# Hybrid decoder trunk on 8 cores: Strassen outputs stored from ScalarE's DMA queue, direct outputs staged in a buffer of their own

## The chip, the cores and the metric

One Trainium2 chip, all 8 cores, one launch. The time of a run is the device time of the slowest core in microseconds. Each core works for itself: it holds the tokens that its own share of the output needs, and nothing is sent between cores.

## The reference

One layer of a decoder, for a prompt of 2048 tokens (width 1024) and a group of 8 samples of 4 tokens. What matters here is its first step:

```python
h = rmsnorm(x, w['norm1_g'])
proj = jnp.einsum('nld,dc->nlc', h, w['w_in'])
qa, ka, va, qb, kb, vb, zc = jnp.split(proj, IN_SPLITS, axis=-1)
```

The columns of `proj` feed a sliding-window attention (A), a dilated attention (B) and a recurrent mixer (C). Their outputs go through `w_out`, a residual add, an MLP and a last norm. All values are float32.

## The kernel before

The function `project` computes `proj` in the first 390 us or so; attention, the recurrent mixer and the output stage follow, each from `project`'s outputs in DRAM. Matmuls are made from a high and a low part of each operand (`passes`: high by high, high by low, low by high), and the parts are made on the chip: ScalarE copies the high part, VectorE subtracts for the low one.

`project` has three parts. The value columns come first, token tile by token tile. Then 10 column blocks are made for all tokens by **Strassen passes**, and last 10 blocks for the late tokens alone by **direct passes**.

Strassen passes: the tokens are in 3 chunks of 684 columns (two halves of 342), the blocks in 5 pairs, so there are 15 passes q = 0 to 14 (`NPS`), chunk `q // 5`. A pass makes 7 products of 12 matmuls each, in a ring of 6 PSUM banks. ScalarE copies the first product into the staging buffer (`snap`, L659) and VectorE adds the others to it (`join`, L802; 7 joins a pass, the last in `join_3`). The staging buffer `stage` holds two passes of four 342-column quarters. The weights of a pass are loaded by `load_wa` (L335); GpSimd makes four sums of them (`sums`, L542 to L547); ScalarE makes the high parts (`high_a` L630, `high_s` L635) and VectorE the low ones (L792, L797). When a chunk ends, the next chunk's seven operands are made in the same way: `high_h` (L650) on ScalarE, `low_h` (L785) on VectorE. Operands 0 to 4 are made in the chunk's last pass, 5 and 6 in the next chunk's first pass, after the old chunk's products have released their places. TensorE waits for each operand ahead of the product that reads it.

The results are stored by SyncE: `store(q)` waits for all 7 joins of pass q and issues 2 to 8 DMAs (`pieces_of`: a block goes whole to `projT`, or cut in 256-token segments to `zseg`). A semaphore of each half of the staging buffer (`f_stored`) counts them; `snap` and the first join of pass q + 2 wait for it.

Direct passes q = 15 to 19: two blocks each, 24 matmuls of 388 columns a block. Weights go through ScalarE (`direct_high_w`, L674) and VectorE (`direct_low_w`, L840), three buffers in turn; ScalarE evicts each block to the staging buffer (`direct_evict`, L682), in the same halves as before, and SyncE stores it (`store_direct`, L361). `direct_evict` waits for the stores that last used its half: for q = 15 and 16 those of Strassen passes 13 and 14, after that those of direct pass q - 2.

The order of each engine's queue is written out by hand. On SyncE, for each q: the weight load of pass q + 2 (from pass 14 on, of q + 3), in q = 16 also 8 loads for the attention stage (`ahead.load`, L976), then the store of pass q - 1, then at a chunk's first pass the load of the next chunk's rows (`load_h`, L344). On ScalarE, a Strassen pass q is:

```python
high_a(q + 1)            # weights of the next pass
snap(q)
if begun: high_h(begun, 5); high_h(begun, 6)   # q = 5, 10
if edge: high_h(edge, 0)                       # q = 4, 9
high_s(q + 1)            # waits for GpSimd's sums
if edge: high_h(edge, 1 to 4)
```

On VectorE, at a chunk's first pass: `join_4(q - 1)`, `join_3(q - 1)`, `low_h(begun, 5)`, `low_h(begun, 6)`, and then the joins and low parts of pass q. On ScalarE, a direct pass q is `direct_high_w(q + 1)`, then two `direct_evict`.

The buffer `more` holds three operands of the later chunks ahead of their split; nothing in the direct part uses it.

Of the kernel before, what the change touches and what calls it, by code (L numbers as in the profile page):

```python
# [42 lines left out]
NL = T - LATE  # L43
WB = 10
K0, ZK, ZR = 0, 3, 6
ZSEG = 256
# [60 lines left out]
CHUNKS = [(0, 342), (684, 342), (1368, 342), (LATE, NL // 2)]  # L107
NC = 342
# [8 lines left out]
NJ = 7  # L117
NPR = len(PRODUCTS)
PART = KH * NC
PP = WB // 2  # L120
NPS = EARLY_CHUNKS * PP
NPQ = NPS + PP
# [6 lines left out]
def project(nc, outer, ahead, x_tile, x_new, x_chunk, x_last, g1, ones, ident, w_fm, w_v, projT, zseg, lateT, vtok):  # L129
# [9 lines left out]
    with ExitStack() as ctx:  # L139
# [81 lines left out]
        direct_w_low = s.sem(n_("direct_w_low"))  # L221
        direct_done = s.sem(n_("direct_done"))
        direct_out = s.sem(n_("direct_out"))
        block = ctx.enter_context(nc.Block())

        place = lambda of, j: (HIGH_PLACE[j] if of is hh else j) * PART
# [26 lines left out]
        pieces = lambda of, i: of[:, place(of, ORDER[i]):place(of, ORDER[i]) + 2 * NL].rearrange("p (k t) -> p k t", k=2)  # L253
        direct_h = lambda of, k: pieces(of, k // 2)[:, k % 2, :]
        direct_bank = lambda u: bank[(6 + u) % len(bank)][:, 0:NL]
        direct_stage = lambda q, f: stage[:, q % 2 * 4 * NC + f * NL:q % 2 * 4 * NC + (f + 1) * NL]

        def direct_w(of, f, k):
            at = (DIRECT_BLOCKS[f][k // KH] * KH + k % KH) * P
# [9 lines left out]
        def pieces_of(q):  # L269
            c, i = divmod(q, PP)  # L270
            if c == EARLY_CHUNKS:
                return [None, None]
            c0, c1 = CHUNKS[c][0], CHUNKS[c][0] + 2 * NC
            out = []
            for f in range(2):
                if 2 * i + f < ZK:
                    out.append((f, 2 * i + f, None, c0, c1))
                    continue
                for seg in range(SEQ // ZSEG):
                    lo, hi = max(c0, ZSEG * seg - 1), min(c1, ZSEG * (seg + 1))  # L280
                    if lo < hi:
                        out.append((f, 2 * i + f, seg, lo, hi))
                if c1 == T:
                    out.append((f, 2 * i + f, None, SEQ - 1, T))
            return out
# [16 lines left out]
        def _(sp):  # L302
# [41 lines left out]
                    sp.dma_start(both(c)[:, ks, :], of[:, ks, :]).then_inc(h_in[h], 16)  # L344


            def store(q):
                c0 = CHUNKS[q // PP][0]
                sp.wait_ge(joined, NJ * (q + 1))
                for f, block_, seg, lo, hi in pieces_of(q):  # L350
                    at = (q % 2 * 4 + 2 * f) * NC - c0
                    to = (projT[block_, :, lo:hi] if seg is None else
                          zseg[seg, :, block_ - ZK, lo - ZSEG * seg + 1:hi - ZSEG * seg + 1])
                    sp.dma_start(to, stage[:, at + lo:at + hi]).then_inc(f_stored[q % 2], 16)


            def store_direct(q):
                for f in range(2):
                    u = 2 * (q - NPS) + f
                    sp.wait_ge(direct_out, u + 1)  # L360
                    sp.dma_start(lateT[u], direct_stage(q, f)).then_inc(f_stored[q % 2], 16)  # L361

            sp.dma_start(g[:, :], g1).then_inc(g_in, 16)
            load_beside(0)
# [22 lines left out]
            for q in range(NPQ):  # L387
                if 1 <= q <= NPS - 1:
                    load_wa(q + 2)
                if NPS - 1 <= q <= NPS + 1:  # L390
                    load_wa(q + 3)
                if q == NPS + 1:
                    ahead.load(sp)
                if q > NPS:
                    store_direct(q - 1)
                elif q:
                    store(q - 1)
                if q % PP == 0 and q // PP + 1 < len(CHUNKS):
                    load_h(q // PP + 1)
            store_direct(NPQ - 1)  # L400
            for i in range(2):
                sp.wait_ge(v_stored[i], 16 * ((NT + 1 - i) // 2))
                sp.wait_ge(f_stored[i], sent(NPQ + i))

        def passes(pe, out, wh_, wl_, mh, ml, first, last):
            pe.matmul(out, wh_, mh, start=first, stop=False)  # L406
# [168 lines left out]
        def _(act):  # L575
# [83 lines left out]
                act.activation(keep(q, 0, n), pbank(q, P1, n), ACT.Copy).then_inc(kept, 1)  # L659


            def direct_high_h(i):
                act.wait_ge(p_done, NPR * (NPS - 1) + i + 1)
                act.wait_ge(normed, KC * len(CHUNKS))
                act.activation(pieces(hh, i), both(EARLY_CHUNKS)[:, 2 * i:2 * i + 2, :], ACT.Copy).then_inc(direct_h_high, 1)
# [11 lines left out]
            def direct_evict(q, f):  # L677
                u = 2 * (q - NPS) + f
                act.wait_ge(direct_done, u + 1)
                if f == 0:  # L680
                    act.wait_ge(f_stored[q % 2], sent(q))
                act.activation(direct_stage(q, f), direct_bank(u), ACT.Copy).then_inc(direct_out, 1)  # L682

            act.wait_ge(g_in, 16)
# [27 lines left out]
            for q in range(NPS):  # L712
                edge = (q + 1) // PP if (q + 1) % PP == 0 and q + 1 < NPS else 0
                begun = q // PP if q % PP == 0 else 0
                if q + 1 < NPS:
                    high_a(q + 1)
                else:
                    direct_high_w(NPS)
                snap(q)
                if begun:  # L720
                    high_h(begun, 5)
                    high_h(begun, 6)
                if edge:
                    high_h(edge, 0)
                if q + 1 < NPS:
                    high_s(q + 1)
                if edge:
                    for i in (1, 2, 3, 4):
                        high_h(edge, i)
            for i in range(KC // 2):  # L730
                direct_high_h(i)
            for q in range(NPS, NPQ):
                if q + 1 < NPQ:
                    direct_high_w(q + 1)
                for f in range(2):
                    direct_evict(q, f)

# [2737 lines left out]
```

## Time and profile before

| | us |
|---|---|
| median of 3 runs | 1066.54 |
| the runs | 1066.54, 1061.61, 1069.31 |
| the profiled execution | 1063.68 |
| its span, slowest core (core 5) | 1061.8 |
| spans of the 8 cores | 1046.8 to 1061.8 |

The profile is of one execution. The span is the time from the first to the last instruction of a core; the execution's own time has some 2 us around it. The engines are PE (TensorE), DVE (VectorE), ACT (ScalarE), POOL (GpSimd) and SP (SyncE); SPq is SyncE's queue. In a timeline a row is a start, a duration, the engine and the line, what is written from what, how many instructions were merged, and in brackets how long the engine had been idle and what ended that. Starts and ends of neighbours overlap by about 0.1 us.

### The profile page before, as it was taken

Reading aid. Unit: us, or ns where it says so; the run is one execution under the profiler, and the core shown is the slowest. Engines: PE = TensorE matmul, PEld = TensorE weight load, DVE = VectorE, ACT = ScalarE, POOL = GpSimd, SP = SyncE. Lnnn points to the kernel's source line nnn. Section 1 sums busy time; section 2 is a strip of 40 time slices with the busy share of each in tenths; the row PEclk is TensorE's granted clock in tenths of the full one; section 3 lists DMA queues with packets and bytes.
Section 4 is the critical chain, followed back from the end, with each engine's and each line's share of the span. In section 5 each row is a group of like instructions: output and inputs, shape, how many; then the busy total and the mean of one; then the engine's idle time right before and its main releaser. Section 6 shows DMA issues by size and latency. Waiting matters only on the chain. (4 is left out here: it accounts for less than half of the span.)

```text
span 1061.8 us, 27220 instructions; the slowest of 8 cores (1046.8 to 1061.8 us)
## 1 busy us (share of the span) xinstructions
PE 894.4 (84%) x11465; PEld 816.9 (77%) x11465; DVE 627.6 (59%) x1004; ACT 455.9 (43%) x768; POOL 365.4 (34%) x448
## 2 busy tenths in 40 slices
PE   3788998998999795777667889797887799999996
PEld 3787798897899782445456777677886799999995
DVE  2479567986977114433776677686233676664443
ACT  4656422522523214521676556564221444443341
POOL 2777349559640002101264752374300012220000
PEclk9999999999999896887577999899889899999998
DMA  9253453484469935731103122212132246565552
GB/s 269 101 152 95 139 177 111 105 225 130 106 184 146 173 113 163 210 71 35 54 14 92 28 59 59 71 16 36 20 58 91 80 159 182 183 189 180 179 172 89
DMA packets 100360, 125.22 MB, mean 118 GB/s; under 512 B 54696, under 2 KB 82156, under 8 KB 96400
## 3 DMA queue, kind: packets, MB, share of 16 engines
q1 hardware_dynamic: 100240, 123.49, 42.7%
q8 instruction: 91, 1.49, 0.6%
q14 instruction: 29, 0.24, 0.1%
HBM read 103.29 MB, written 20.16 MB: 116 GB/s over the span
## 5 line engine op out<-in xcount | busy, mean ns | idle before, releaser
L406 PE MATMUL p_bank<-p_hh,p_wh 128*128 128x342 f32 (+1 forms) x500 | 165.1, 330 | 20.9 <-DVE p_wsl L840 7.0
L407 PE MATMUL p_bank<-p_hl,p_wh 128*128 128x342 f32 (+1 forms) x500 | 162.3, 325 | 0.0
L406 PEld LDWEIGHTS p_bank<-p_hh,p_wh 128*128 128x128 f32 x500 | 95.3, 191 | 27.2 <-DVE p_wsl L797 9.0
L3286 DVE TENSOR_TENSOR l_first_w_low<-l_first_w,l_wh 128x1024 fp32r<-128x1024 f32 x54 | 66.5, 1233 | 63.1 <-ACT l_wh L3235 63.1
L407 PEld LDWEIGHTS p_bank<-p_hl,p_wh 128*128 128x128 f32 x500 | 95.6, 191 | 0.0
L3235 ACT ACTIVATE l_wh<-l_first_w 128x1024 fp32r<-128x1024 f32 x54 | 57.1, 1058 | 65.8 <-DMA l_first_w<-w_late 59.9
L408 PE MATMUL p_bank<-p_hh,p_wsl 128*128 128x342 f32 (+1 forms) x256 | 82.5, 322 | 0.0
L3357 POOL TENSOR_TENSOR l_u<-l_u 128x260 f32<-128x260 f32 x32 | 24.2, 757 | 165.4 <-DVE l_u L3310 165.4
L408 PE MATMUL p_bank<-p_hh,p_wal 128*128 128x342 f32 (+1 forms) x244 | 79.8, 327 | 0.0
L3206 PE MATMUL l_bank<-l_u_high,l_wh 128*128 128x260 f32 x256 | 73.6, 288 | 0.0
L3206 PE MATMUL l_bank<-l_h_high,l_wh 128*128 128x260 f32 x256 | 72.5, 283 | 0.6 <-DVE l_h_low L3300 0.6
L3207 PE MATMUL l_bank<-l_h_low,l_wh 128*128 128x260 f32 x256 | 72.1, 282 | 0.0
L3207 PE MATMUL l_bank<-l_u_low,l_wh 128*128 128x260 f32 x256 | 72.1, 282 | 0.0
L406 PE MATMUL p_bank<-p_wvh,p_xh 128*128 128x384 f32 (+2 forms) x136 | 50.9, 374 | 17.5 <-DVE p_xl L751 17.5
L560 POOL TENSOR_TENSOR p_squares<-p_squares 128x512 f32<-128x512 f32 (+3 forms) x34 | 45.2, 1328 | 39.4 <-ACT p_squares L599 38.1
L792 DVE TENSOR_TENSOR p_wal<-p_war,p_wh 128x1536 fp32r<-128x1536 f32 x15 | 31.6, 2103 | 43.0 <-POOL p_wsr L547 37.9
L802 DVE TENSOR_TENSOR p_stage<-p_stage,p_bank 128x342 f32<-128x342 f32 x105 | 50.1, 505 | 8.5 <-PE p_bank L408 6.9
L3208 PE MATMUL l_bank<-l_u_high,l_first_w_low 128*128 128x260 f32 x192 | 54.2, 283 | 0.0
L3208 PE MATMUL l_bank<-l_h_high,l_first_w_low 128*128 128x260 f32 x192 | 54.2, 282 | 0.0
L542 POOL TENSOR_TENSOR p_wsr<-p_war 128x512 f32<-128x512 f32 x15 | 28.0, 1864 | 72.8 <-PE p_bank L408 72.8
L635 ACT ACTIVATE p_wh<-p_wsr 128x2048 fp32r<-128x2048 f32 x15 | 28.8, 1923 | 53.5 <-POOL p_wsr L547 53.5
L407 PE MATMUL p_bank<-p_wvl,p_xh 128*128 128x384 f32 (+2 forms) x136 | 49.1, 361 | 0.0
(430 smaller groups left out, 2583.6 us busy)
## 6 DMA issues: line engine op xcount, KB each, us to landing
l_first_w<-w_late SPq DMA_DIRECT2D x54, 512.0 KB, 3.8
p_war<-w_fm SPq DMA_DIRECT2D x19, 1024.0 KB, 7.6
l_wr<-w_late SPq DMA_DIRECT2D x18, 512.0 KB, 3.8
cp_z<-zseg SPq DMA_DIRECT2D x7, 899.5 KB, 5.3
p_rows<-x_chunk SPq DMA_DIRECT2D x4, 1368.0 KB, 9.7
zseg<-p_stage SPq DMA_DIRECT2D x35, 128.5 KB
p_xr<-x_tile SPq DMA_DIRECT2D x8, 512.0 KB, 4.2
out_projT<-p_stage SPq DMA_DIRECT2D x9, 342.0 KB
```

The source lines that it names most:

```text
L406: pe.matmul(out, wh_, mh, start=first, stop=False)
L407: pe.matmul(out, wh_, ml, start=False, stop=False)
L408: return pe.matmul(out, wl_, mh, start=False, stop=last)
L560: pool.tensor_tensor(to[:, 0:k, 0:n], squares[:, 0:k, 0:n], squares[:, k:2 * k, 0:n], ALU.add).then_inc(folded, 1)
L635: act.activation(wslot(wh[q % 2], S1, 4), ws[q % 2][0][:, :], ACT.Copy).then_inc(w_high, 1)
L792: dve.tensor_tensor(low, raw, wslot(wh[q % 2], A11, 3).bitcast(F32), ALU.subtract).then_inc(w_low, 1)
L802: dve.tensor_tensor(keep(q, to, n), keep(q, of, n), pbank(q, p, n), ALU.add).then_inc(joined, 1)
L3206: pe.matmul(out(n), w, high[:, k0 + k, :], start=(first and k == 0), stop=False)
L3207: pe.matmul(out(n), w, low[:, k0 + k, :], start=False, stop=False)
L3208: mm = pe.matmul(out(n), v, high[:, k0 + k, :], start=False, stop=(last and k == UNIT_K - 1))
L3235: act.activation(wh[u % NH][:, :, :], wr[u % NR], ACT.Copy).then_inc(w_high, 1)
L3286: dve.tensor_tensor(wl[u % NR], wr[u % NR], wh[u % NH][:, :, :].bitcast(F32), ALU.subtract).then_inc(w_low, 1)
```

## The change

SyncE no longer issues `store(q)`. ScalarE does, at two kinds of places: in Strassen pass q it stores pass q - 1 after its snapshot, and pass 14's store stands in the first direct pass, between `direct_high_w(16)` and the first eviction. The store still waits for all joins of its pass. The direct outputs go to `more`, two passes of two blocks, with a semaphore pair of their own (`d_stored`); an eviction waits only for the direct stores of pass q - 2, so those of q = 15 and 16 wait for no store. SyncE still issues the direct stores.

```diff
--- before.py
+++ after.py
@@ -221,6 +221,7 @@
         direct_w_low = s.sem(n_("direct_w_low"))
         direct_done = s.sem(n_("direct_done"))
         direct_out = s.sem(n_("direct_out"))
+        d_stored = [s.sem(n_(f"d_stored{i}")) for i in range(2)]
         block = ctx.enter_context(nc.Block())
 
         place = lambda of, j: (HIGH_PLACE[j] if of is hh else j) * PART
@@ -253,7 +254,7 @@
         pieces = lambda of, i: of[:, place(of, ORDER[i]):place(of, ORDER[i]) + 2 * NL].rearrange("p (k t) -> p k t", k=2)
         direct_h = lambda of, k: pieces(of, k // 2)[:, k % 2, :]
         direct_bank = lambda u: bank[(6 + u) % len(bank)][:, 0:NL]
-        direct_stage = lambda q, f: stage[:, q % 2 * 4 * NC + f * NL:q % 2 * 4 * NC + (f + 1) * NL]
+        direct_stage = lambda q, f: more[:, (q % 2 * 2 + f) * NL:(q % 2 * 2 + f + 1) * NL]
 
         def direct_w(of, f, k):
             at = (DIRECT_BLOCKS[f][k // KH] * KH + k % KH) * P
@@ -344,21 +345,11 @@
                     sp.dma_start(both(c)[:, ks, :], of[:, ks, :]).then_inc(h_in[h], 16)
 
 
-            def store(q):
-                c0 = CHUNKS[q // PP][0]
-                sp.wait_ge(joined, NJ * (q + 1))
-                for f, block_, seg, lo, hi in pieces_of(q):
-                    at = (q % 2 * 4 + 2 * f) * NC - c0
-                    to = (projT[block_, :, lo:hi] if seg is None else
-                          zseg[seg, :, block_ - ZK, lo - ZSEG * seg + 1:hi - ZSEG * seg + 1])
-                    sp.dma_start(to, stage[:, at + lo:at + hi]).then_inc(f_stored[q % 2], 16)
-
-
             def store_direct(q):
                 for f in range(2):
                     u = 2 * (q - NPS) + f
                     sp.wait_ge(direct_out, u + 1)
-                    sp.dma_start(lateT[u], direct_stage(q, f)).then_inc(f_stored[q % 2], 16)
+                    sp.dma_start(lateT[u], direct_stage(q, f)).then_inc(d_stored[q % 2], 16)
 
             sp.dma_start(g[:, :], g1).then_inc(g_in, 16)
             load_beside(0)
@@ -393,14 +384,13 @@
                     ahead.load(sp)
                 if q > NPS:
                     store_direct(q - 1)
-                elif q:
-                    store(q - 1)
                 if q % PP == 0 and q // PP + 1 < len(CHUNKS):
                     load_h(q // PP + 1)
             store_direct(NPQ - 1)
             for i in range(2):
                 sp.wait_ge(v_stored[i], 16 * ((NT + 1 - i) // 2))
-                sp.wait_ge(f_stored[i], sent(NPQ + i))
+                sp.wait_ge(f_stored[(NPS + i) % 2], sent(NPS + i))
+                sp.wait_ge(d_stored[(NPS + i) % 2], 32 * ((PP + 1 - i) // 2))
 
         def passes(pe, out, wh_, wl_, mh, ml, first, last):
             pe.matmul(out, wh_, mh, start=first, stop=False)
@@ -659,6 +649,16 @@
                 act.activation(keep(q, 0, n), pbank(q, P1, n), ACT.Copy).then_inc(kept, 1)
 
 
+            def store(q):
+                c0 = CHUNKS[q // PP][0]
+                act.wait_ge(joined, NJ * (q + 1))
+                for f, block_, seg, lo, hi in pieces_of(q):
+                    at = (q % 2 * 4 + 2 * f) * NC - c0
+                    to = (projT[block_, :, lo:hi] if seg is None else
+                          zseg[seg, :, block_ - ZK, lo - ZSEG * seg + 1:hi - ZSEG * seg + 1])
+                    act.dma_start(to, stage[:, at + lo:at + hi]).then_inc(f_stored[q % 2], 16)
+
+
             def direct_high_h(i):
                 act.wait_ge(p_done, NPR * (NPS - 1) + i + 1)
                 act.wait_ge(normed, KC * len(CHUNKS))
@@ -677,8 +677,8 @@
             def direct_evict(q, f):
                 u = 2 * (q - NPS) + f
                 act.wait_ge(direct_done, u + 1)
-                if f == 0:
-                    act.wait_ge(f_stored[q % 2], sent(q))
+                if f == 0 and q - NPS >= 2:
+                    act.wait_ge(d_stored[q % 2], 32 * ((q - NPS) // 2))
                 act.activation(direct_stage(q, f), direct_bank(u), ACT.Copy).then_inc(direct_out, 1)
 
             act.wait_ge(g_in, 16)
@@ -717,6 +717,8 @@
                 else:
                     direct_high_w(NPS)
                 snap(q)
+                if q:
+                    store(q - 1)
                 if begun:
                     high_h(begun, 5)
                     high_h(begun, 6)
@@ -732,6 +734,8 @@
             for q in range(NPS, NPQ):
                 if q + 1 < NPQ:
                     direct_high_w(q + 1)
+                if q == NPS:
+                    store(NPS - 1)
                 for f in range(2):
                     direct_evict(q, f)
```

## Rows read from the trace of the kernel before

**Rows 1.** The page's first line: span and instructions of the profiled core (core 5).
```profile
span 1061.8 us, 27220 instructions; the slowest of 8 cores (1046.8 to 1061.8 us)
```
**Rows 2.** Busy time by stretch, core 5: per engine, granted clock, DMA share, GB/s.
```profile
118.00:340.00 222.00, 206.59 (x1271) 200.51 (x1272) 167.99 (x181) 79.47 (x73) 124.34 (x66) 0.99 0.59 155
...
215.00:225.00 10.00, 10.00 (x66) 10.00 (x65) 7.15 (x8) 2.51 (x2) 3.17 (x4) 1.00 0.99 332
...
340.00:392.00 52.00, 44.76 (x243) 44.03 (x242) 10.80 (x7) 11.68 (x14) 0.00 (x0) 0.93 0.70 142
```
**Rows 3.** TensorE's waits, 118 to 400 us: who, total, times, longest.
```profile
PE p_bank L406 <- DVE p_wsl L840: 7.0, 1, 7.0
...
PE p_bank L406 <- DVE p_hl L785: 0.4, 2, 0.2
```
**Rows 4.** ScalarE's waits in the same stretch.
```profile
ACT p_wh L635 <- POOL p_wsr L547: 53.5, 11, 8.7
...
ACT p_stage L682 <- DMA out_projT<-p_stage: 23.4, 2, 16.9
...
ACT p_stage L659 <- DMA out_projT<-p_stage: 12.5, 3, 7.4
```
**Rows 5.** Line 354, SyncE's Strassen stores to zseg: ns min/median/max.
```profile
L354 SPq DMA_DIRECT2D zseg<-p_stage x70: 319/442/1622, 152.5 to 345.3; - x70
```
**Rows 6.** SyncE's timeline: start, us, line, operation, count.
```profile
204.57 2.76 SPq L354 DMA_DIRECT2D zseg<-p_stage  x6
...
260.48 3.71 SPq L354 DMA_DIRECT2D zseg<-p_stage  x8
...
280.55 3.69 SPq L354 DMA_DIRECT2D zseg<-p_stage  x8
...
361.38 31.14 SPq L361 DMA_DIRECT2D out_lateT<-p_stage  x10
```
**Rows 7.** ScalarE's timeline, core 5, at the chunk starts and ends.
```profile
196.46 1.05 ACT L650 ACTIVATE p_hh<-p_more 128x1026 fp32r<-128x1026 f32 x1
...
197.41 1.71 ACT L650 ACTIVATE p_hh<-p_rows 128x342 fp32r<-128x342 f32 x2
...
263.95 1.93 ACT L635 ACTIVATE p_wh<-p_wsr 128x2048 fp32r<-128x2048 f32 x1 [3.69 <-POOL p_wsr L547]
```
**Rows 8.** VectorE's timeline, core 5, at the chunk starts and ends.
```profile
203.62 0.92 DVE L802 TENSOR_TENSOR p_stage<-p_stage,p_bank 128x342 f32<-128x342 f32 x2
...
204.47 1.47 DVE L785 TENSOR_TENSOR p_hl<-p_more,p_hh 128x1026 fp32r<-128x1026 f32 x1
...
268.16 1.57 DVE L785 TENSOR_TENSOR p_hl<-p_more,p_hh 128x1368 fp32r<-128x1368 f32 x1
```
**Rows 9.** TensorE, core 5: sixth product of passes 5 and 10.
```profile
206.51 0.39 PE L406 MATMUL p_bank<-p_hh,p_wh 128*128 128x342 f32 x1 [0.19 <-DVE p_hl L785]
...
282.48 0.40 PE L406 MATMUL p_bank<-p_hh,p_wh 128*128 128x342 f32 x1 [0.17 <-DVE p_hl L785]
```
**Rows 10.** Timelines of ScalarE and TensorE, core 5, direct part.
```profile
377.80 0.88 ACT L682 ACTIVATE p_stage<-p_bank 128x388 f32<-128x388 f32 x2 [7.15 <-DMA out_lateT<-p_stage]
...
382.86 0.44 PE L406 MATMUL p_bank<-p_hh,p_wh 128*128 128x388 f32 x1 [0.25 <-DVE p_wal L840]
```
**Rows 11.** The same of core 0: third pair, last pass, its two evictions.
```profile
371.77 0.88 ACT L682 ACTIVATE p_stage<-p_bank 128x388 f32<-128x388 f32 x2 [11.42 <-DMA out_lateT<-p_stage]
...
376.83 0.69 PE L406 MATMUL p_bank<-p_hh,p_wh 128*128 128x388 f32 x1 [5.33 <-DVE p_wal L840]
...
383.60 0.50 ACT L682 ACTIVATE p_stage<-p_bank 128x388 f32<-128x388 f32 x1 [8.38 <-PE p_bank L408]
...
387.85 0.50 ACT L682 ACTIVATE p_stage<-p_bank 128x388 f32<-128x388 f32 x1 [3.76 <-PE p_bank L408]
```
**Rows 12.** Core 0: landing of pass 8's weight load (line 335), and ScalarE's use.
```profile
DMA to landing us min/median/max: 13.5/13.5/13.5
...
221.87 1.49 ACT L630 ACTIVATE p_wh<-p_war 128x1536 fp32r<-128x1536 f32 x1 [4.75 <-PE p_bank L408]
```

## The prediction

> **What bounds the kernel now.** I read the span of the profiled core first [rows 1], then the busy time by stretch [rows 2], then who waits for whom in the projection stage [rows 3, 4], and last the timelines around each place that the diff touches [rows 5 to 12]. The profiled execution took 1063.68 us, 1.9 us of it outside the span; the median of the three runs is 1066.54 us, 2.9 us above it. I make the sum against the profiled execution and add the result to the median. What a measurement of this kernel can tell from no change is about 1%, 10.7 us.
>
> The change lies in two stretches of the projection stage: the Strassen part (118 to 340 us on core 5) and the direct part (340 to 392 us). The cores share no work, and what follows starts when the projection block ends, so a shift of its end passes to the end of the span. In the Strassen part TensorE is busy 206.6 of 222 us at full clock [rows 2]: it is the bound, and only what makes TensorE wait counts. Its waits in the whole stage are short [rows 3]: the largest is one stall of 7.0 us in the direct part (weights of the third pass, split by DVE L840); the waits for the late halves of a new chunk (L785) are 0.4 us in two places. So ScalarE's long waits for stores cost less than they look [rows 4]: 12.5 us at the snapshot (L659), 23.4 us at the direct eviction (L682). Only the latter holds up weights that TensorE needs soon. ScalarE also idles 53.5 us for GpSimd's weight sums before L635: room in which other things on its queue could stand.
>
> **What moves: 86 store DMAs from SyncE's queue to ScalarE's.** From the piece list there are 24, 31 and 31 for the three chunks, 2 to 8 for each of the 15 passes. Their price on ScalarE is not in the trace of before, as nothing is issued there. Nearest rows: on SyncE an issue to the segments has a median of 0.44 us, from 0.32 to 1.62 [rows 5], and whole stores, six in 2.76 us and eight in 3.69 us, come to 0.46 us each [rows 6]. The lower bound is nothing; as the upper one I put 1 us each on average, between the median and the longest. I take 0.46 us.
>
> In an ordinary pass the store stands between the snapshot and the high half of the next sums, L635. It needs at most 3.7 us there, and GpSimd's sums are what ScalarE waits for, 3 to 9 us (53.5 us in 11 waits) [rows 4]. I cost these at nothing; at 1 us an issue a pass with eight would lose some 3 us of that cover, and VectorE's L797 would be late next. At a chunk's last pass the store also stands ahead of the first high half of the next chunk. The store at 260.48 [rows 6] delays ScalarE's L635 from 263.95 [rows 7] to about 265.5; the next late half, VectorE at 268.16 [rows 8], then waits some 0.4 us. I add 0.4 us once (the first chunk's end has six pieces and is free).
>
> **The two chunk starts are the main cost.** In pass 5 (and 10) ScalarE's order becomes: snapshot, store of the pass before, high halves 5 and 6 of the new chunk. Now the high halves follow the snapshot at once, at 196.46 and 197.41 [rows 7], some seven microseconds early. The store, though, waits for the last join of the pass before, and VectorE does that join (the pair at 203.62) just ahead of the late half 5, at 204.47 [rows 8]. SyncE's row shows the store starting at 204.57, when the join is done [rows 6]. In the changed kernel ScalarE sits at this wait, then issues six DMAs (to 207.33), then makes high half 5: two activations, 1.4 us (from 196.46 to the end of the 342-column one, 1.05 plus about 0.4 [rows 7]), done near 208.75. VectorE, which would have gone on at 204.5, stands idle until about 208.85: 4.35 us. TensorE has no reserve: at 206.51 it already waits 0.19 us for this very half [rows 9]. So TensorE loses 4.35 us. In pass 10 there are eight issues, 280.55 to 284.24 [rows 6], so 3.69 + 1.4 + 0.1 plus what the join leaves, 5.3 us; TensorE waits there already as well, at 282.48 [rows 9].
>
> Nothing gives these back: the next sums, high halves and loads are all released by TensorE's own products, so they shift with it. And a stall this long costs clock. On core 0 TensorE idles 5.33 us before the last pass; the unit after it ends 6.77 us after its start (376.83 to the eviction at 383.60), the next takes 4.25 us (383.60 to 387.85) [rows 11]. The extra 2.5 us are TensorE partly at the lower of its two levels, 1.2 instead of 2.4 GHz, after that idle; the granted clock of core 5's direct part, with its 7.0 us stall, is 0.93 against 0.99 ahead of it [rows 2]. I take 2.5 us for each chunk start. Bounds for both starts together: from below 3.0 us (free issue, only the wait and the activation, no clock lost), from above 26 us (1 us an issue: 1.5 + 6 and 1.5 + 8, twice 2.5 for the clock, and 4 for ordinary passes uncovered). Taken: 4.35 + 5.3 + 5.0 = 14.65 us.
>
> **Loads beside stores.** The weights of pass 8 queue behind the 2.7 MB of a chunk's rows. On core 0 they land 13.5 us after an issue at 208.0, so at 221.5, and ScalarE uses them at 221.87, as soon as TensorE frees the place [rows 12]: 0.3 us of reserve. The store of pass 5 now stands behind them in the same queue; in a queue of its own it can go between. It is 0.70 MB (two blocks of 128 x 684 words), at the 332 GB/s of that stretch [rows 2] 2.1 us, so the weights come 1.8 us late at most, and the sums, the split and TensorE after them. Below: nothing, if the order stays. I take 1.8 us, as the store surely starts while the load is running. By the Trainium skill (DMA: Bandwidth & Descriptors, Queues, rings and completion order) each DMA engine takes turns between the queue rows that have work, a packet at a time, so the load would not keep its lead; by it the term is the 1.8 us, and by strict order of issue 0.
>
> SyncE loses the stores and the waits for joins. Its loads are released by TensorE's products and go out in time today, so I cost this at nothing; the chunk loads come 0.4 us earlier at most.
>
> **The direct part.** The change removes ScalarE's wait for Strassen stores before the first two pairs of direct outputs (23.4 us on core 5 [rows 4]) and so the 7.0 us stall. What is late next? ScalarE's third pair still waits until the first pair's store has landed, at 377.80 on core 5 [rows 10]; behind that eviction stand the last pass's weights, which reach TensorE 5.06 us later (371.77 to 376.83 on core 0 [rows 11], 377.80 to 382.86 on core 5 [rows 10]). That store is issued by SyncE after ten loads, at 361.38 [rows 6], two of them weights of 1 MB and eight the inputs of the next stage, while the DMA engines are busy 0.70 of the time [rows 2]; its bytes and its place behind these are not changed. Core 0 shows the pattern to come: no stall at the third pass, one of 5.33 us at the last. Core 5 loses 7.0 + 0.25 us and about 2.5 of clock now, core 0 5.33 + 2.5: I take the difference, -1.9 us. Bounds: if the landing stays at 377.80, TensorE merely waits once for longer (about 9 us) and the part ends some 2.5 us later; if it came 9 us earlier there would be no stall, -9.8 us. The Trainium skill speaks against the latter (DMA: Bandwidth & Descriptors, Rules for kernel authors): spreading DMAs over issuing engines brings no bandwidth, since all run on the same 16 DMA engines; by it the term is between -1.9 and 2.5.
>
> **Sum:** 14.65 + 0.4 + 1.8 - 1.9 = 15.0 us: 1063.7 + 15.0 = 1078.7 for the profiled execution, 1066.5 + 15.0 = 1081.5 us for the median.
>
> **Rivals.**
> A: issuing on ScalarE is nearly free, and TensorE's stalls are too short to lose clock: 3.0 + 0.4 + 1.8 - 1.9 = 3.3, 1069.8 us. For it: SyncE's issues are longest where its queue is full, ScalarE's will be short. Against: the shortest issue of all 70 still takes 0.32 us [rows 5].
> B, the other side: queue depth is what held everything. SyncE's queue, free of 86 stores, brings the first direct outputs down 9 us sooner (it decides from a landing about 29 us after the direct part starts, now 38 on core 5), and issues into an empty queue cost next to nothing: 3.0 - 9.8 = -6.8, 1059.7 us. For it: the stall of 7.0 us is real and its wait goes. Against: on core 0, too, ScalarE's third pair waits 11.42 us for that landing [rows 11], and the loads ahead of it stay.
> C: issues on ScalarE are dearer than on SyncE, about 1 us: the chunk starts and uncovered passes near their upper bound, 26 + 1.8 - 1.9 = 26, 1092 us at the far end, 1087 halfway. For it: both queues then ask for descriptors at once. Against: no row.
>
> **Chances.** Forecast 0.58, A 0.15, B 0.08, C 0.19. The forecast's own range is 1075 to 1088. Slower by over 1% (above 1077.2) takes most of the forecast and C, 0.74; within 1% A, the forecast's lower end and half of B, 0.22; faster 0.04. The range 1067 to 1090 leaves out B, the far end of C and a little of A.
>
> **What would show it.** In the changed profile: store issues on ScalarE's queue of 0.3 to 0.5 us; in passes 5 and 10 a gap of VectorE from the last join to L785 of 4 to 5.5 us, and TensorE waiting as long for L785, not 0.2 us; granted clock below 1 just after; TensorE's wait for L840 in the third pass gone and one of 4 to 9 us before the last. It is wrong if high halves 5 of a new chunk do not wait for the join, if TensorE shows no new stall near these two places, or if the direct part loses all its stalls.

## The result and the profile after

The changed kernel is slower: the ratio to the kernel before is 1.0131, 95% interval 1.0084 to 1.0177, or +13.9 us on the 1064.6 us that the kernel before took beside it. The median of its own four runs, 1091.3 us, is no use here, as in two of them one half of the chip ran at a lower clock; the other two took 1077.2 and 1081.5 us. The profiled one is that of 1077.2 us. Its page begins:

```profile
span 1075.4 us, 27221 instructions; the slowest of 8 cores (1058.9 to 1075.4 us)
```

The slowest core is now core 7. Core 5, which the rows of before show, has a span of 1067.2 us and is read first. TensorE's waits on it, 118 to 345 us (who, total, times, longest):

```profile
PE p_bank L396 <- DVE p_hl L789: 9.8, 2, 5.4
PE p_bank L396 <- DVE p_wsl L801: 7.9, 6, 2.0
PE p_bank L396 <- DVE p_stage L806: 5.0, 5, 1.6
```

The first row was 0.4 us in two places [rows 3] (the matmul of L406 is now L396, the late half of L785 is L789). The two waits stand at the start of the second chunk (pass 5) and of the third (pass 10), and their total is 9.8 or 9.9 us on every one of the 8 cores. The next three fences follow them. ScalarE's timeline, core 5:

```profile
205.04 2.80 ACTq L659 DMA_DIRECT2D zseg<-p_stage  x6
207.97 1.06 ACT L640 ACTIVATE p_hh<-p_more 128x1026 fp32r<-128x1026 f32 x1 [10.27 <-issue]
208.94 1.71 ACT L640 ACTIVATE p_hh<-p_rows 128x342 fp32r<-128x342 f32 x2
...
287.24 3.74 ACTq L659 DMA_DIRECT2D zseg<-p_stage  x8
291.10 1.06 ACT L640 ACTIVATE p_hh<-p_more 128x1026 fp32r<-128x1026 f32 x1 [11.99 <-issue]
```

VectorE's timeline, core 5:

```profile
204.09 0.92 DVE L806 TENSOR_TENSOR p_stage<-p_stage,p_bank 128x342 f32<-128x342 f32 x2
...
209.44 1.23 DVE L789 TENSOR_TENSOR p_hl<-p_more,p_hh 128x1026 fp32r<-128x1026 f32 x1 [4.43 <-ACT p_hh L640]
...
292.57 1.23 DVE L789 TENSOR_TENSOR p_hl<-p_more,p_hh 128x1026 fp32r<-128x1026 f32 x1 [5.36 <-ACT p_hh L640]
```

TensorE's timeline, core 5:

```profile
211.24 0.55 PE L396 MATMUL p_bank<-p_hh,p_wh 128*128 128x342 f32 x1 [4.44 <-DVE p_hl L789]
...
278.67 0.42 PE L396 MATMUL p_bank<-p_hh,p_wh 128*128 128x342 f32 x1 [2.04 <-DVE p_wsl L801]
...
294.37 0.62 PE L396 MATMUL p_bank<-p_hh,p_wh 128*128 128x342 f32 x1 [5.37 <-DVE p_hl L789]
...
392.44 0.69 PE L396 MATMUL p_bank<-p_hh,p_wh 128*128 128x388 f32 x1 [4.78 <-DVE p_wal L844]
```

Read across: the last join of the old pass is VectorE's at 204.09; ScalarE has stood still for it, issues six DMAs from 205.04, and makes the high half from 207.97, where it made it at 196.46 before [rows 7]. VectorE idles 4.43 us for that half and TensorE 4.44 us (0.19 before [rows 9]). In pass 10 it is eight DMAs, 3.74 us, and TensorE waits 5.37 us (0.17 before [rows 9]). An issue costs the same here as on SyncE, median 468 ns against 442 [rows 5]; core 5, all 70 of the segments:

```profile
L659 ACTq DMA_DIRECT2D zseg<-p_stage x70: 326/468/1847, 153.0 to 358.5; - x70
```

After each stall TensorE is below full clock. Busy time and granted clock (the number after POOL) just behind the first and the second:

```profile
211.30:216.50 5.20, 5.20 (x24) 5.20 (x25) 5.17 (x5) 1.14 (x1) 0.00 (x0) 0.67 0.33 101
294.40:299.00 4.60, 4.60 (x16) 4.60 (x17) 4.57 (x5) 1.17 (x1) 0.00 (x0) 0.50 0.40 104
299.00:305.00 6.00, 6.00 (x36) 6.00 (x36) 3.75 (x6) 1.95 (x2) 3.83 (x4) 0.91 0.95 267
```

0.50 is the lower of its two levels, 1.2 GHz. TensorE is busy throughout, so the clock takes some 0.33 x 5.2 = 1.7 us behind the first, and 0.50 x 4.6 + 0.09 x 6 = 2.8 us behind the second. (By the starts of the same matmuls TensorE falls 1.5 and 2.6 us further back there.)

The chunk end cost more than thought: the wait of 2.04 us at 278.67 was 0.32 us. VectorE makes the late half of the sums (L801) 5.6 us later than before, where TensorE's lag at that point is 4.9 us, and takes 3.39 us for it in place of 2.28. The timeline of core 5 shows why, after and then before:

```profile
274.89 1.57 POOL L532 TENSOR_TENSOR p_wsr<-p_war 128x512 f32<-128x512 f32 x1 [6.03 <-PE p_bank L398]
...
275.22 3.39 DVE L801 TENSOR_TENSOR p_wsl<-p_wsr,p_wh 128x2048 fp32r<-128x2048 f32 x1
```
```profile
269.65 2.28 DVE L797 TENSOR_TENSOR p_wsl<-p_wsr,p_wh 128x2048 fp32r<-128x2048 f32 x1
...
269.94 3.14 POOL L542 TENSOR_TENSOR p_wsr<-p_war 128x512 f32<-128x512 f32 x1 [6.02 <-PE p_bank L408]
```

Both read SBUF at the same time in either kernel. Before, VectorE began 0.29 us ahead of GpSimd's sum, and the sum was long; now GpSimd begins 0.33 us ahead, and VectorE's operation is long. It is so on all 8 cores: 2.28 or 2.29 us before, 3.38 to 3.40 after. Behind the wait of 2.04 us the clock was low as well:

```profile
279.60:283.00 3.40, 3.40 (x13) 2.99 (x12) 3.40 (x3) 0.00 (x0) 3.32 (x3) 0.50 0.00 0
```

That costs nothing in the end: by the fourth product of the pass TensorE is as far behind as right after the wait (6.67 us), since two waits of 0.85 and 0.84 us in the products between shrink to 0 and 0.27.

In the direct part the stall of the third pass is gone and one before the last pass has come, 4.78 us at 392.44. ScalarE there, core 5:

```profile
360.86 0.49 ACT L682 ACTIVATE p_more<-p_bank 128x388 f32<-128x388 f32 x1 [5.10 <-issue]
...
387.39 0.88 ACT L682 ACTIVATE p_more<-p_bank 128x388 f32<-128x388 f32 x2 [14.35 <-DMA out_lateT<-p_more]
```

The third pair of evictions waits 14.35 us for the first pair's store (7.15 us before [rows 10]), which SyncE issues at 366.40, behind the eight loads of the next stage. From the first direct matmul to the end of the last eviction the mean of the 8 cores is 51.4 us, against 51.9 us before. The last eviction comes on average 13.2 us later (402.4 against 389.2), on the latest core 15.8 us (407.5 against 391.7). What follows takes no longer on average (663.2 us, 665.5 before), but on single cores it is up to 7.7 us longer or shorter, so that the span of core 5 grows by 5.4 us only and that of core 6 by 25.6.

### The profile page after: what moved, and what is told of

Read it like the earlier page. It is cut to its first block and busy times, and to the rows that moved or that the text cites. A ratio compares the mean times of both kernels' runs of the same rounds, so it can differ in the third digit from the quotient of the medians.

```text
span 1075.4 us, 27221 instructions; the slowest of 8 cores (1058.9 to 1075.4 us)
## 1 busy us (share of the span) xinstructions
PE 898.1 (84%) x11465; PEld 823.4 (77%) x11465; DVE 627.6 (58%) x1004; ACT 454.8 (42%) x768; POOL 359.9 (33%) x448
## 5 line engine op out<-in xcount | busy, mean ns | idle before, releaser
L396 PE MATMUL p_bank<-p_hh,p_wh 128*128 128x342 f32 (+1 forms) x500 | 167.1, 334 | 31.1 <-DVE p_hl L789 9.8
L396 PEld LDWEIGHTS p_bank<-p_hh,p_wh 128*128 128x128 f32 x500 | 97.2, 194 | 36.4 <-issue 13.9
L396 PE MATMUL p_bank<-p_wvh,p_xh 128*128 128x384 f32 (+2 forms) x136 | 51.3, 377 | 18.1 <-DVE p_xl L755 18.1
L532 POOL TENSOR_TENSOR p_wsr<-p_war 128x512 f32<-128x512 f32 x15 | 22.3, 1488 | 92.9 <-PE p_bank L398 83.6
L398 PE MATMUL p_bank<-p_wvh,p_xl 128*128 128x384 f32 (+2 forms) x136 | 49.4, 363 | 0.0
```

The source lines that it names most:

```text
L398: return pe.matmul(out, wl_, mh, start=False, stop=last)
```

## The experiments

The theory: TensorE pays at the two chunk starts, since the store stands ahead of the new operands on ScalarE (wait for the join, issues, activation, then low clock); the direct part only moves its stall, as the first direct store keeps its place behind loads. Rivals: the loss is that of DMAs sharing the engines from two queues, or that of the buffer or the direct part. Ratios are to the kernel before, with 95% intervals; "latest" is the start of the latest of the 8 cores' last evictions, in the one profiled execution (391.7 before, 407.5 after).

| kernel | ratio | latest, us |
|---|---|---|
| the change | 1.0131 [1.0084, 1.0177] | 407.5 |
| e1, operands ahead of the store | 1.0035 [1.0007, 1.0063] | 393.8 |
| e4, wait kept, issues behind | 1.0042 [1.0020, 1.0065] | 398.7 |
| e9, twice the issues | 1.0199 [1.0168, 1.0231] | 412.9 |
| e2, e1 and the chunk ends | 1.0015 [0.9984, 1.0046] | 392.7 |
| e8, e2 with rows loaded later | 1.0013 [0.9988, 1.0038] | 390.6 |
| e3, only the buffer | 1.0001 [0.9978, 1.0024] | 390.5 |
| e7, only the order of the store | 0.9999 [0.9975, 1.0024] | 388.8 |
| e6, both | 0.9942 [0.9921, 0.9963] | 382.8 |
| e5, direct stores from ScalarE | 1.0025 [0.9996, 1.0054] | 393.6 |
| e10, e6 with rows loaded later | 1.0022 [0.9999, 1.0045] | 393.0 |

**e1, the operands ahead of the store.** In the changed kernel, at passes 5 and 10 alone:

```diff
                 snap(q)
-                if q:
+                if q and not begun:
                     store(q - 1)
                 if begun:
                     high_h(begun, 5)
                     high_h(begun, 6)
...
                 if q + 1 < NPS:
                     high_s(q + 1)
+                if begun:
+                    store(q - 1)
```

> The changed kernel, with one difference: in the two first passes of a chunk (5 and 10) ScalarE makes high halves 5 and 6 and the high half of the next sums before the store, not after it. Theory (the order on ScalarE's queue is the cost): TensorE's waits of 4.4 and 5.4 us for L789 fall back to 0.2 us each, no low clock behind them; the extra wait at the end of the second chunk (2.0 in place of 0.3 us) stays. The time goes down by about 12 us against the changed kernel, to a ratio of 1.000 to 1.004 against the kernel before. Rival 1 (store issues on ScalarE cost in every pass): the ratio stays above 1.007. Rival 2 (two queues slow the loads down): the two waits go, but others in loads and sums take their place, and the ratio stays above 1.007.

TensorE on core 1, the slowest:

```profile
205.18 0.40 PE L396 MATMUL p_bank<-p_hh,p_wh 128*128 128x342 f32 x1 [0.19 <-DVE p_hl L791]
...
274.05 0.42 PE L396 MATMUL p_bank<-p_hh,p_wh 128*128 128x342 f32 x1 [2.09 <-DVE p_wsl L803]
```

The wait at the chunk start is the 0.19 us of before, and the time falls from 1.0131 to 1.0035: some three quarters of the loss is the place of two of the fifteen stores. The wait at the chunk end stays. Another has come: the weights of pass 8 land late on all 8 cores, most on core 3, whose last eviction is the latest. ScalarE and TensorE there:

```profile
230.17 1.49 ACT L620 ACTIVATE p_wh<-p_war 128x1536 fp32r<-128x1536 f32 x1 [11.24 <-DMA p_war<-w_fm]
...
241.79 0.62 PE L396 MATMUL p_bank<-p_hh,p_wh 128*128 128x342 f32 x1 [5.02 <-DVE p_stage L808]
```

So rival 2 has a place in what is left, though not in the size that it gave: on the mean of the 8 cores TensorE falls back 1.4 us between pass 5 and pass 8 against the kernel before (0.2 to 5.0), and 1.5 us by the chunk end. (These distances compare where the same matmul starts, in one execution of each kernel.)

**e4, the wait without the issues.** ScalarE waits for the join at the same place, but the DMAs follow the operands:

```diff
                 snap(q)
-                if q:
+                if q and not begun:
                     store(q - 1)
                 if begun:
+                    act.wait_ge(joined, NJ * q)
                     high_h(begun, 5)
                     high_h(begun, 6)
+                    store(q - 1)
```

> The changed kernel, but in passes 5 and 10 ScalarE waits for the last join of the pass before ahead of high halves 5 and 6 as in the changed kernel, and issues the store's DMAs only behind them. It separates the wait from the issues. Theory (wait and issues add up): TensorE's two waits for L789 fall from 4.4 and 5.4 us to about 1.6 us each (2.8 and 3.75 us of issues gone), the clock stays at its full level, and the time goes down by about 8 us against the changed kernel: ratio 1.003 to 1.008. Rival (the issues are free, the wait with its round trip is all): the two waits stay near 4 to 5 us, ratio near 1.013.

TensorE on core 2, the slowest:

```profile
206.12 0.40 PE L396 MATMUL p_bank<-p_hh,p_wh 128*128 128x342 f32 x1 [1.52 <-DVE p_hl L791]
...
285.15 0.39 PE L396 MATMUL p_bank<-p_hh,p_wh 128*128 128x342 f32 x1 [1.53 <-DVE p_hl L791]
```

The wait and the activation alone are 1.5 us at each start, on every core, the clock behind them is 1.00, and their time is not to be told from e1's. The issues make up the rest of 4.44 and 5.37 us: 2.9 and 3.8 us, which is what six and eight of them take in ScalarE's row.

**e9, twice the issues, the same bytes.** In the changed kernel `pieces_of` cuts each piece of passes 4 and 9 in two:

```diff
+            if q in (PP - 1, 2 * PP - 1):
+                out = [(f, b, seg, a, z) for f, b, seg, lo, hi in out
+                       for a, z in ((lo, (lo + hi) // 2), ((lo + hi) // 2, hi))]
             return out
```

> The changed kernel, with each store DMA of passes 4 and 9 cut into two by columns: the same bytes from the same place, 12 issues in place of 6 and 16 in place of 8. Theory (the issues on ScalarE are what holds the high half 5): TensorE's wait for it grows by 6 x 0.46 = 2.8 us to some 7.2 us in pass 5 and by 8 x 0.46 = 3.7 us to some 9 us in pass 10, and with a little more low clock the ratio to the kernel before goes from 1.013 to 1.018 to 1.023. Rival (the bytes of the store or the wait for the join set the delay): the waits stay at 4.4 and 5.4 us, ratio 1.011 to 1.015.

TensorE on core 3, the slowest:

```profile
210.59 0.62 PE L399 MATMUL p_bank<-p_hh,p_wh 128*128 128x342 f32 x1 [7.25 <-DVE p_hl L792]
...
297.52 0.63 PE L399 MATMUL p_bank<-p_hh,p_wh 128*128 128x342 f32 x1 [9.15 <-DVE p_hl L792]
```

In the changed kernel core 3 waits 4.44 and 5.38 us there. It is now +2.8 and +3.8 us for six and eight issues more, and the ratio goes up by 0.7%, as the theory had it. The bytes and the join are the same, so the count of issues sets this delay. On cores 0 to 3 the direct part starts 6.8 us later than in the changed kernel, and 6.6 us of that are these waits. They are firmer evidence than the ratio, as the granted clock of cores 4 to 7 was 0.81 for 113 to 193 us of this execution. On core 3 the clock is hardly worse than in the changed kernel: 0.66 and 0.50 in the 5.2 us behind the two stalls, against 0.69 and 0.50.

**e2, the chunk ends as well.** e1 with `high_h(edge, 0)` ahead of the store too; against the changed kernel:

```diff
                 snap(q)
-                if q:
-                    store(q - 1)
                 if begun:
...
                 if edge:
                     high_h(edge, 0)
+                if q and not begun:
+                    store(q - 1)
                 if q + 1 < NPS:
                     high_s(q + 1)
+                if begun:
+                    store(q - 1)
```

> As the kernel with the high halves first, and also at the end of a chunk (passes 4 and 9) the first high half of the next chunk goes ahead of the store, so that every store stands where ScalarE waits for GpSimd's sums. Theory: the wait at the end of the second chunk falls from 2.0 to 0.3 us as well; some 1 to 2 us less than with the high halves first alone; ratio to the kernel before 0.997 to 1.002, since the direct part gains up to 3 us. Rival (stores on ScalarE cost in ordinary passes): the ratio stays above 1.005 with new waits in ordinary passes.

TensorE on core 7, the slowest:

```profile
239.99 0.40 PE L396 MATMUL p_bank<-p_hh,p_wh 128*128 128x342 f32 x1 [3.49 <-DVE p_stage L808]
...
274.38 0.43 PE L396 MATMUL p_bank<-p_hh,p_wh 128*128 128x342 f32 x1 [0.33 <-DVE p_wsl L803]
```

The chunk end's wait is back at 0.33 us, and with it VectorE's operation on this core at 2.28 us and GpSimd's sum at 3.15; the gain, 0.2%, lies within the two intervals. What stays, as in e1, is a wait in pass 8, 3.49 us at 239.99: on this core the weights of pass 8 land 5.1 us after their place is free, and ScalarE starts at 228.37 only:

```profile
228.37 1.49 ACT L620 ACTIVATE p_wh<-p_war 128x1536 fp32r<-128x1536 f32 x1 [9.71 <-DMA p_war<-w_fm]
```

On all 8 cores they land 0.8 to 6.0 us late in e2, and between 0.1 us early and 1.8 us late in e3, where SyncE stores. (The kernel before, with the same Strassen part as e3, has them 0.2 to 2.4 us early on the six cores whose landing is on record, so some 2 us of this vary between executions.) So with the stalls gone the load does lose time to a store beside it. TensorE falls back 1.4 us on average for it between pass 5 and pass 8, 0.2 to 4.4 on single cores, against 0.2 us on average in e3; nowhere else in the Strassen part does e2 lose anything. In the changed kernel these weights are late on core 7 alone, by 1.5 us: the stall and the low clock ahead of it, which e1 and e2 lack, give it the time.

**e8, the rows out of the way.** e2, and SyncE loads the next chunk's rows one pass later, behind the weights:

```diff
-                if q % PP == 0 and q // PP + 1 < len(CHUNKS):
+                if q % PP == 1 and q // PP + 1 < len(CHUNKS):
```

> As e2, but the rows of the next chunk are loaded one pass later, behind the weights of pass 8 (and of pass 3) in SyncE's queue. Theory (the store on ScalarE's queue and the chunk's rows slow pass 8's weights, which in e2 land 1 to 6 us after their place is used): the weights land 3 us or more ahead of need on every core, the wait of ScalarE, GpSimd and TensorE in pass 8 (3.5 us on core 7 in e2) goes, ratio 0.2 to 0.4% below e2, 0.997 to 1.000. Rival (that lateness costs nothing in the end, as other slack takes it): ratio as e2.

The weights of pass 8 now land 6 us or more ahead on every core, but the ratio is that of e2. On core 7 TensorE waits elsewhere, 3.23 us at 158.07, in chunk 0, as VectorE stands 4.5 us for the rows of the next chunk, which come later too:

```profile
DVE p_rows L780 <- DMA p_rows<-x_chunk: 4.5, 1, 4.5
```

TensorE no longer falls back between pass 5 and pass 8, but it does so by some 1.5 us on average in chunk 0: e8 pays for the late weights with late rows.

**e3, e7, e6: the direct part without the move.** These start from the kernel before, with all stores on SyncE. e3 takes the new buffer and its semaphores alone; e7 only puts the first direct store ahead of the next stage's eight loads; e6 does both:

```diff
-                if q == NPS + 1:
-                    ahead.load(sp)
                 if q > NPS:
                     store_direct(q - 1)
                 elif q:
                     store(q - 1)
+                if q == NPS + 1:
+                    ahead.load(sp)
```

> The kernel before with one half of the change: direct outputs staged in the buffer of their own, with their own semaphores; SyncE stores everything as before. Theory: the third direct pass no longer waits, but the last pass still waits for the landing of the first direct outputs, so the direct part ends 0 to 3 us earlier and the ratio to the kernel before is 0.997 to 1.001. Strassen part as before: waits for L785 of 0.2 us. Rival 1 (the removed wait was what paced the direct part): 7 to 10 us less, ratio 0.990 to 0.993. Rival 2 (a longer single stall costs more clock than two short ones): 2 to 3 us more, ratio 1.002 to 1.003.

> The kernel before with only this order changed (first direct store ahead of the next stage's loads), direct outputs still in the shared staging halves. If the place in the queue is all that matters, as e6: 0.991 to 0.995. If the buffer of its own matters too: the third pass still stalls up to 7 us on some cores for its weights because the first eviction waits for the store of pass 13, ratio 0.996 to 1.000.

> SyncE issues all stores again as before, the direct outputs have their own staging, and the first direct store stands ahead of the next stage's eight loads. Theory (place in the queue): as e5 in the direct part, 38 to 41 us from first to last eviction, and the Strassen part of before, with neither the waits at the chunk starts nor a late load of pass 8: ratio 0.991 to 0.995. Rival (full DMA engines): last-pass stall of 4 to 9 us as in e3, ratio 0.999 to 1.002. A second rival: the projection ends earlier but the next stage waits for its loads, ratio 0.997 to 1.000 with the last eviction 7 us earlier.

e3, ScalarE on core 7, the third pair:

```profile
374.51 0.88 ACT L684 ACTIVATE p_more<-p_bank 128x388 f32<-128x388 f32 x2 [17.77 <-DMA out_lateT<-p_more]
```

e7, ScalarE on core 1, first, second and third pair:

```profile
349.40 0.88 ACT L682 ACTIVATE p_stage<-p_bank 128x388 f32<-128x388 f32 x2 [8.31 <-DMA out_projT<-p_stage]
...
364.84 0.88 ACT L682 ACTIVATE p_stage<-p_bank 128x388 f32<-128x388 f32 x2 [12.76 <-DMA out_projT<-p_stage]
...
367.77 0.88 ACT L682 ACTIVATE p_stage<-p_bank 128x388 f32<-128x388 f32 x2 [0.26 <-DMA out_lateT<-p_stage]
```

e6, core 5: SyncE, ScalarE, and all that TensorE still waits for in the direct part:

```profile
346.10 1.32 SPq L362 DMA_DIRECT2D out_lateT<-p_more  x2
347.46 0.78 SPq L978 DMA_DIRECT2D pa_ahead_high<-mask_w  x1
```
```profile
366.56 0.88 ACT L684 ACTIVATE p_more<-p_bank 128x388 f32<-128x388 f32 x2 [10.07 <-DMA out_lateT<-p_more]
```
```profile
PE p_bank L408 <- DVE p_wal L842: 0.5, 1, 0.5
```

With the buffer alone the wait moves to the third pair (17.77 us) and the last pass stalls; with the order alone the third pair is free (0.26 us), but the first two wait for Strassen stores (8.31 and 12.76 us). TensorE then stalls ahead of the fourth pass, 5.38 us on core 1, not of the third as expected. Only both together leave TensorE without a stall of over 0.5 us: the direct part takes 43.2 us on average, 43.9 at most, against 51.9 before, 51.5 in e3 and 46.6 in e7 (50.4 on its slowest core). The time is that of the slowest core: nothing beyond the interval for either alone, 0.58% for both. e6 is the version that beats both kernels. The rival of full DMA engines falls for this stall: the same bytes in another order land in time, the third pair at 366.56 in place of 377.80 [rows 10].

**e5, direct stores from ScalarE.** e2, with ScalarE issuing each direct store behind its eviction, in place of `store_direct`:

```diff
                 act.activation(direct_stage(q, f), direct_bank(u), ACT.Copy).then_inc(direct_out, 1)
+                act.wait_ge(direct_out, u + 1)
+                act.dma_start(lateT[u], direct_stage(q, f)).then_inc(d_stored[q % 2], 16)
```

> As e2 (own store order at chunk starts and ends), and the direct outputs are issued by ScalarE right after each eviction in place of SyncE behind the next stage's loads. Theory (the first direct outputs land late because of their place behind eight loads in SyncE's queue): they land within some 10 us of their eviction, the third pair of evictions follows TensorE without a wait for lateT, the last pass has no stall for L84x of over 1 us, the direct part from first to last eviction is 38 to 41 us in place of 46 to 51, ratio 0.993 to 0.996. Rival (the DMA engines are full, so the place in a queue means little): the third pair still waits over 5 us for lateT, ratio as e2, 1.000 to 1.003.

On five cores the direct part is 43 to 44 us; on cores 0, 1 and 3 it is still 50 us, and the ratio is no better than e2's: the theory's number missed. ScalarE on core 0:

```profile
352.75 6.55 ACTq L675 DMA_DIRECT2D out_lateT<-p_more  x1
359.40 1.91 ACT L665 ACTIVATE p_wh<-p_wsr 128x2048 fp32r<-128x2048 f32 x1 [6.68 <-issue]
```

One issue holds ScalarE for 6.55 us, and the weights of the third pass stand behind it; a later one takes 3.52 us. The same core has its pass-8 weights 6.1 us late. On cores 1 and 3 no direct store's issue is longer than 0.37 and 1.95 us; there the third pair waits 11.53 and 9.96 us for the first pair's landing, and TensorE stalls 3.7 us before the last pass. That wait is over 6 us on every core, as the rival said, where the theory had none. Why the one issue took so long was not tried. The DMA engines are full in these 10 us (their share in 350 to 360 us, counted by the starts of transfers, is above 1), but it is so on all 8 cores.

**e10, e6 with the rows one pass later,** as in e8 (the same edit).

> e6 (SyncE stores all, own staging, first direct store ahead of the next stage's loads) with the next chunk's rows loaded one pass later, as in e8. Theory (e8 showed that an early landing of pass 8's weights is worth nothing measurable): ratio as e6, 0.992 to 0.996. Rival (the few tenths of a us by which those weights are late in e6 add up with the others): 0.2% better, 0.989 to 0.993.

Both expectations missed: it is 0.8% slower than e6. VectorE on core 6, the slowest, stands 9.3 us for rows of the next chunk (two waits, longest 6.3), which now also queue behind a store's wait for its joins on SyncE:

```profile
DVE p_rows L776 <- DMA p_rows<-x_chunk: 9.3, 2, 6.3
```

On average TensorE falls back 3.3 us in chunk 0, 2.7 us more by the second product of pass 8 and 3.8 us between passes 12 and 14, where e6 keeps up with the kernel before.

## Why the prediction was right, and where its steps were not

The direction and the size were right (+15.0 us forecast, +13.9 measured, interval 8.9 to 18.8), and so was the main cause: the chunk starts. That the size came so near is partly luck: two terms were too large, by 2.8 and 1.8 us, two too small, by 1.3 and 1.4 us.

| term | forecast, us | core 5, us | mean of 8 cores, us |
|---|---|---|---|
| waits at the chunk starts | 9.65 | 9.45 | 9.5 |
| low clock behind them | 5.0 | 4.5, of which 2.1 stay | 2.2 stay |
| chunk end | 0.4 | 1.7 | 1.7 |
| loads beside stores | 1.8 | 0 | 0 |
| direct part | -1.9 | -2.8 | -0.5 |
| sum | 15.0 | 10.5 | 12.9 |

The last eviction comes 11.0 us later on core 5 and 13.2 us on average; 0.5 and 0.4 us of that are there already at the start of pass 5.

- **Chunk starts.** "4.35 + 5.3" came out as 4.44 - 0.19 and 5.37 - 0.17 of new wait. Ordinary passes cost nothing, as forecast: core 5 is 0.5 us behind in all of passes 1 to 4, and 13.84 us in all of passes 12 to 14. e4 and e9 show its parts: 1.5 us for wait and activation, and 0.47 us an issue. With rival A the issues would be nearly free; they are not. With rival C they would be 1 us each; the median is 0.47.
- **Clock.** The term was too large as a loss, though not as a slowdown. TensorE loses 1.7 + 2.8 us, but part of it comes out of later waits that would have been there anyway: the wait for the late sums in pass 8, 2.21 us before, is 1.77 us. From the stall in pass 5 to that wait core 5 falls back only 0.2 us further, from the stall in pass 10 to the end of the part 1.9 us. "Nothing gives these back" was wrong by that much.
- **Chunk end.** The step was right to see the store at 260.48 push L635, but took VectorE's work as of fixed length. The slip of 0.7 us made GpSimd's next sum the first of the two, and that is the other 1.1 us. By the Trainium skill (SBUF — State Buffer, Who interferes with whom) an operation of VectorE with both inputs in SBUF and one of GpSimd that reads SBUF shut each other out, and the order of issue decides who waits; the rows agree, 2.28 beside 3.14 us and 3.39 beside 1.57.
- **Loads beside stores.** The mechanism exists (e2), yet in the changed kernel the stalls pay for it in time, except on core 7. Counting both at full price was the mistake: the terms are not independent. Without the stalls the size is about right on average, 1.4 us in e2, but the bound is not: the weights come up to 6.0 us late there, not 1.8 at most, and one core loses 4.4 us. By the Trainium skill (DMA: Bandwidth & Descriptors, Queues, rings and completion order) the DMA engines take turns between queues by packet; the landings in e2, up to 6.0 us late against 1.8 in e3, agree.
- **Direct part.** The stall moved to the last pass, as predicted. It is worth less than forecast on average, since four of the eight cores had only the last-pass stall already, like core 0 [rows 11].
- **Rival B** fell as a forecast: relieving SyncE's queue of 86 stores let the third pair go 34 us after the part's first matmul on core 5, in place of 38, not at the 29 us from which B decides. But that point and its bound of -9.8 us were within reach: in e6 it is 29.5 us, without a stall and with -8.7 us in the direct part, by the order on one queue and not by a second queue. The Trainium skill's rule that more issuing engines bring no bandwidth (DMA: Bandwidth & Descriptors, Rules for kernel authors) agrees with the change; it was no reason against an earlier landing, as e6 gets one from the same bytes in another order.

What stays open: why the late weights of pass 8 cost one core 0.2 us and another 4 to 5, and the 6.55 us issue of e5.

## What to carry to other kernels

A store that is moved to a compute engine takes along its wait and, here, about 0.47 us an issue; look at which instruction stands behind it, and whether the bound engine has any reserve for that one. Where two waits stand in series, taking away one moves the stall and the time stays: e3 and e7 gain nothing clear of the noise, e6 gains 0.58%. A small store that an engine will wait for goes ahead of bulk loads in its queue, and terms of a sum that share the same slack are not added at full price.

## What the runs showed of the hardware

- One DMA issue on ScalarE's queue, with a median of 0.34 us there, held the engine for 6.55 us on one core of e5. The share of the DMA engines was above 1 in these 10 us, but so it was on the other seven cores, so the reason is open.
- What a stall cost in clock was not set by its length alone. Behind the same wait of 4.44 to 4.46 us the granted clock of the eight cores of the changed kernel was 0.50 to 0.73 over the next 5.2 us, and behind 5.37 to 5.41 us it was 0.50 to 0.67. In e9, on cores 0 to 3, it was 0.50 to 0.70 behind 7.25 to 7.29 us and 0.50 to 0.53 behind 9.15 to 9.21 us. Behind the waits of 1.5 us in e4 it was 1.00 (core 2).
- Which of two operations of VectorE and GpSimd began first, by 0.3 us, went with which of them was 1 to 2 us longer; a slip of 0.7 us turned it round on every core, and e2, which takes the slip away, turned it back.
